# An eight-core hybrid layer: new issue orders and merged operations in its linear recurrence

### What is the reference?

```python
# forget gate, per direction:
f = lb + (1.0 - lb) * sigmoid(z);  log_f = log(f);  k = 1.0 - f
# S_t = diag(f_t) S_{t-1} + k_t outer v_t, o_t = S_t^T q_t, chunkwise:
b = cumsum(log_f)                            # within a chunk
o_inter = einsum(q * exp(b), S)
a = causal(q * exp(b) . k * exp(-b));  o_intra = a @ v
S = exp(b_last) * S + einsum(k * exp(b_last - b), v)
# both directions, 4 heads of 128:
o_h = o_fwd + o_bwd
o_h = o_h * rsqrt(mean(square(o_h), axis=-1) + RMS_EPS) * hg_norm_gain
o_h = o_h * silu(g_h)
y = concat([o_a, o_h]) @ w_out + b_out
r = ALPHA * x + y
r = (r - mean(r)) * rsqrt(var(r) + LN_EPS) * ln_gain + ln_bias
```

### What does the change do?

The loop of each engine is split into one for the forward and one for the backward direction, with its own order in each. On DVE the scan of unit `n + 2` and the products of `n + 1` now stand ahead of the states of `n`; on ACT the gate of `n + 2` comes first and the decay exponentials of `n + 1` after it; on PE the gate's projection comes ahead of the transposes and the outputs. In the backward direction the square comes ahead of the exponentials, the output gate's projection is that of `n - 1`, and the product that writes `OH` is made one step later. The reciprocal root of the RMS norm is no longer an exponential of its own: its logarithm is added to that of the gate (`addlog`), and one exponential serves both. The two halves of an output tile share a two-bank tile and one residual operation. A small DVE product of the LayerNorm becomes two small ACT operations, and the running totals lie in longer rows, which drops a copy per unit. GpSimd's first LayerNorm product stands between its two state products. The gate's logarithm is computed in place, in `X`, and the two decay exponentials swap their buffers and their order.

```diff
-    BKV, BY1 = PV[0][:, 0, :], PV[0][:, 1, :]
+    BY = PV[0]
     BT, BA = PV[1][:, 0, :], PV[1][:, 1, :]
     BV, BO = PR[0][:, :], PR[1][:, :]
+    def bkv(n):
+        return PV[0][:, 0, :] if n < 20 else BV
...
-    TOT = [[A(f"tot{d}{h}", [128, 10], F32) for h in range(4)] for d in range(2)]
+    TOT = [[A(f"tot{d}{h}", [128, 41], F32, at=4 * C_ID + 192 * (4 * d + h)) for h in range(4)] for d in range(2)]
...
             def vblk(T):
+                b = 1 if T in (1, 3) else 0
...
+                    e.wait_ge(S["vvh"], T if T > 4 else T - 1)
+                block8(PR[b][:, :], lambda k: XT[:, T // 4, k, (T % 4) * 128:(T % 4) * 128 + 128], lambda k: W[0][:, k, :], S["pvh"])
...
-            for n in range(-2, 45):
...
+                for half in range(2):
+                    w = W[4] if half == 0 else W[1]
+                    for c in range(8):
+                        lhs = OA[:, c, t:t + 128] if c < 4 else OH[(k // 4) % 2][:, c - 4, tl * 128:tl * 128 + 128]
+                        e.matmul(BY[:, half, :], lhsT=lhs, rhs=w[:, c, :], start=(c == 0), stop=False)
+                    ins = e.matmul(BY[:, half, :], lhsT=ONES16[0:1, :], rhs=BO16[0:1, half * 512:half * 512 + 512], start=False, stop=True)
+                ins.then_inc(S["pY"], 1)
+            for n in range(-2, 20):
+                z, o = n + 2, n - 1
+                zblk(z)
+                if n >= 0:
+                    tmat(n)
+                    vblk(4 + n)
+                else:
+                    vblk(2 * n + 4)
+                    vblk(2 * n + 5)
+                if o >= 0 and unit(o)[3]:
+                    omat(o)
+                if z < 20 and unit(z)[3]:
+                    qhblk(z)
+                if n >= 0:
+                    kvmat(n)
+            for n in range(20, 45):
                 z, o, k = n + 2, n - 1, n - 29
-                here = 0 <= n < 40
-                if 0 <= o < 40 and unit(o)[3]:
-                    omat(o)
-                if here:
-                    tmat(n)
+                bo = 20 <= o < 40 and unit(o)[3]
                 if z < 40:
                     zblk(z)
-                if here:
+                if n < 40:
+                    tmat(n)
+                if o < 40 and unit(o)[3]:
+                    omat(o)
+                if bo:
+                    ghblk(o)
+                if n < 40:
                     kvmat(n)
-                if z < 20 and unit(z)[3]:
-                    qhblk(z)
-                if n < 0:
-                    vblk(2 * n + 4)
-                    vblk(2 * n + 5)
-                if here and n < 20:
-                    vblk(4 + n)
-                if here and n >= 20 and unit(n)[3]:
-                    ghblk(n)
-                if 20 <= o < 40 and unit(o)[3]:
+                if bo:
                     ssmat(o)
                 if 0 <= k < 16:
-                    yhalf(k, 0)
-                    yhalf(k, 1)
+                    ytile(k)
...
+            def fgate(z):
+                d, g, h, local = unit(z)
+                x = X[z % 2][:, 1:513]
+                e.wait_ge(S["pz"], z + 1)
+                if z >= 2:
+                    e.wait_ge(S["vke"], z - 1)
+                e.activation(out=x, in_=BZ, func=AF.Exp, scale=-1.0, bias=dc(D_NZ + 4 * d + h)).then_inc(S["ae"], 1)
+                e.wait_ge(S["ae"], z + 1)
+                e.activation(out=x, in_=x, func=AF.Ln, bias=dc(D_ONE)).then_inc(S["al1"], 1)
+                e.wait_ge(S["al1"], z + 1)
+                e.activation(out=SIG[z % 2][:, :], in_=x, func=AF.Exp, scale=-1.0).then_inc(S["asg"], 1)
+                e.wait_ge(S["asg"], z + 1)
+                e.activation(out=x, in_=SIG[z % 2][:, :], func=AF.Ln, scale=dc(D_OML + 4 * d + h), bias=dc(D_LB + 4 * d + h)).then_inc(S["alf"], 1)
...
+            def decay(u):
+                d, g, h, local = unit(u)
+                e.wait_ge(S["vsu"], u + 1)
+                e.activation(out=X[u % 2][:, 1:513], in_=Y1[u % 2][:, :], func=AF.Exp, scale=-1.0 if d == 0 else 1.0).then_inc(S["akx"], 1)
+                if local:
+                    e.wait_ge(S["akx"], u + 1)
+                    e.activation(out=Y1[u % 2][:, :], in_=Y1[u % 2][:, :], func=AF.Exp, scale=1.0 if d == 0 else -1.0).then_inc(S["aqx"], 1)
...
+            def square(o):
+                x = loc(o) - 16
+                e.wait_ge(S["vo"], x)
...
+            def meansq(o):
+                x = loc(o) - 16
+                e.wait_ge(S["pSS"], x)
+                e.activation(out=RS[:, :], in_=BA, func=AF.Ln, scale=1.0 / 128.0, bias=dc(D_RE)).then_inc(S["alns"], 1)
...
+            def oscale(o):
+                x = loc(o) - 16
+                e.wait_ge(S["vad"], x)
+                e.activation(out=GE[o % 2][:, :], in_=GE[o % 2][:, :], func=AF.Exp, scale=-1.0).then_inc(S["ags"], 1)
+            def moments(k):
+                v = MV[k % 2]
+                e.wait_ge(S["vag"], k + 1)
+                e.activation(out=v[:, 14:15], in_=v[:, 13:14], func=AF.Ln, bias=dc(D_LE)).then_inc(S["alnv"], 1)
+                e.activation(out=v[:, 16:17], in_=v[:, 12:13], func=AF.Identity, scale=-1.0).then_inc(S["amn"], 1)
+                e.wait_ge(S["alnv"], k + 1)
+                e.activation(out=v[:, 14:15], in_=v[:, 14:15], func=AF.Exp, scale=-0.5).then_inc(S["arsv"], 1)
+                e.wait_ge(S["arsv"], k + 1)
+                e.wait_ge(S["amn"], k + 1)
+                e.activation(out=v[:, 15:16], in_=v[:, 16:17], func=AF.Identity, scale=v[:, 14:15]).then_inc(S["anm"], 1)
...
+            for n in range(-2, 20):
+                z, u, o = n + 2, n + 1, n - 1
+                fgate(z)
+                if n >= 0:
+                    ket(n)
+                if u >= 0:
+                    decay(u)
+                if o >= 0 and unit(o)[3]:
+                    ofevac(o)
+                if z < 20 and unit(z)[3]:
+                    qevach(z)
+            for n in range(20, 46):
                 z, u, o, k = n + 2, n + 1, n - 1, n - 30
...
+                bo = 20 <= o < 40 and unit(o)[3]
+                if z < 40:
+                    fgate(z)
+                if n < 40:
+                    ket(n)
+                if o == 19:
+                    ofevac(o)
+                if bo:
+                    square(o)
+                if u < 40:
+                    decay(u)
+                if bo:
+                    ogate(o)
                 if 0 <= k < 16:
+                    moments(k)
+                if bo:
+                    meansq(o)
                 if 0 <= k < 16:
+                    rnorm(k)
+                if bo:
+                    oscale(o)
...
-                e.wait_ge(S["vps"], n + 1)
-                if d == 0:
-                    e.tensor_copy(out=tt[:, 0:1], in_=tt[:, 8:9]).then_inc(S["vca"], 1)
-                else:
-                    e.tensor_copy(out=tt[:, 8:9], in_=tt[:, 0:1]).then_inc(S["vca"], 1)
+            def kprod(u):
+                e.wait_ge(S["akx"], u + 1)
+                if u >= 2:
+                    e.wait_ge(S["pT"], u - 1)
+                    if loc(u - 2) > 0:
+                        e.wait_ge(S["pA"], loc(u - 2))
+                e.scalar_tensor_tensor(out=KE[u % 2][:, :], in0=SIG[u % 2][:, :], scalar=1.0, in1=X[u % 2][:, 1:513],
+                                       op0=ALU.subtract, op1=ALU.mult).then_inc(S["vke"], 1)
...
+            def addlog(o):
+                x = loc(o) - 16
+                e.wait_ge(S["alns"], x)
+                e.wait_ge(S["agl"], x)
+                e.scalar_tensor_tensor(out=GE[o % 2][:, :], in0=RS[:, :], scalar=0.5, in1=GE[o % 2][:, :],
+                                       op0=ALU.mult, op1=ALU.add).then_inc(S["vad"], 1)
...
+            def oprod(o):
+                _, g, h, _ = unit(o)
+                x = loc(o) - 16
+                e.wait_ge(S["vgt2"], x)
+                if 4 - g >= 2 and h == 0:
+                    e.wait_ge(S["pY"], 4 * (3 - g))
+                e.scalar_tensor_tensor(out=OH[(4 - g) % 2][:, h, :], in0=O32[o % 2][:, :], scalar=cc(C_GAIN + h), in1=GE[o % 2][:, :],
+                                       op0=ALU.mult, op1=ALU.mult).then_inc(S["voh"], 1)
+            def resid(k):
+                v, b = MV[k % 2], LNB[k % 4]
+                e.wait_ge(S["pY"], k + 1)
+                e.wait_ge(S[f"xn{k % 4}"], 16 * (k // 4 + 1))
+                e.scalar_tensor_tensor(out=b[:, :].rearrange("p (a c) -> p a c", a=2), in0=b[:, :].rearrange("p (a c) -> p a c", a=2), scalar=ALPHA,
+                                       in1=BY[:, :, :], op0=ALU.mult, op1=ALU.add).then_inc(S["vr"], 1)
...
+            for n in range(-2, 20):
+                z, u = n + 2, n + 1
+                if n >= 0:
+                    scored(n)
+                scan(z)
+                if n >= 0:
+                    vevac(4 + n)
+                if u >= 0:
+                    kprod(u)
+                    qprod(u)
+                if n >= 0:
+                    state(n)
+                else:
```

(154 more changed lines are left out.)

242 lines of the change are left out of this document (43 added, 199 removed).

### Where does the old version spend its time?

How to read it: one execution, slowest core, us unless ns; L and a number is a source line. 1 busy time by engine, 2 the same in 40 slices (tenths; PEclk the granted TensorE clock), 3 DMA queues, 4 the chain that set the end, 5 groups by cost and what they waited for, 6 DMA issues and landing times.

```text
span 662.2 us, 11921 instructions; the slowest of 8 cores (656.2 to 662.2 us)
## 1 busy us (share of the span) xinstructions
PE 516.9 (78%) x3488; PEld 242.8 (37%) x3488; DVE 475.9 (72%) x840; ACT 422.7 (64%) x679; POOL 194.3 (29%) x142
## 2 busy tenths in 40 slices
PE   0889699889987667888888875676887879787791
PEld 0334244445444323444444432233333333343230
DVE  1223068998989866777777776687789888888572
ACT  2345387787876345776777765688877677765331
POOL 6000003221222310033222230021105644456577
PEclk9989899999998798999999998688899798798796
DMA  9999939520315840000000009001101122112233
GB/s 134 155 184 183 199 89 184 112 104 9 113 58 120 124 68 1 1 1 1 1 2 1 2 1 187 6 1 64 65 2 63 65 96 97 65 64 97 96 132 123
DMA packets 29663, 50.81 MB, mean 77 GB/s; under 512 B 1440, under 2 KB 23584, under 8 KB 29472
## 3 DMA queue, kind: packets, MB, share of 16 engines
q0 software_dynamic: 19808, 17.83, 19.8%
q1 hardware_dynamic: 9792, 32.22, 14.3%
HBM read 56.86 MB, written 8.39 MB: 99 GB/s over the span
## 4 chain that ended last, share of the span: by engine, by line
ACT 27%; PE 23%; DVE 22%; issue 16%; DMA 5%; POOL 3%; ACTq 1%; DVEq 1%; another core or an unknown queue 1%; POOLq 0%
PE pr L215 11%; DMA xt<-xT 5%; ACT y L622 4%; DVE y L774 4%; PE ps L215 4%; ACT sig L624 3%; ACT x L620 3%; ACT x L626 3%; DVE rb L721 2%; DVE p L713 2%; PE pr L448 2%; ACT x L582 2%; PE pv L289 2%; DVE y L789 2%; ACT px L546 2%
## 5 line engine op out<-in xcount | busy, mean ns | idle before, releaser
L215 PE MATMUL ps<-xt,w 128*128 128x512 bf16 x576 | 149.4, 406 | 0.2 <-ACT x L620 0.2
L215 PE MATMUL pr<-xt,w 128*128 128x512 bf16 x384 | 94.3, 393 | 4.8 <-DMA w<-w_in 4.8
L934 POOL TENSOR_TENSOR rb<-tg,rb 128x512 f32<-128x512 f32 x16 | 30.3, 1895 | 186.5 <-DVE rb L721 186.5
L215 PEld LDWEIGHTS ps<-xt,w 128*128 128x128 bf16 x576 | 54.7, 103 | 62.9 <-issue 15.2
L980 POOL TENSOR_TENSOR s<-yr,cm 128x384 bf16<-128x384 f32 x32 | 26.5, 828 | 166.8 <-DVE yr L819 166.8
L215 PE MATMUL pr<-w,xs 128*128 128x512 bf16 x160 | 39.4, 411 | 21.8 <-DMA w<-w_in 17.2
L995 POOL TENSOR_TENSOR lnb<-lnb,lnp 128x1024 f32<-128x1024 f32 x16 | 41.2, 2577 | 50.7 <-ACT lnb L653 50.7
L721 DVE RECIPROCAL rb<-pv 128x256 f32<-128x256 f32 x32 | 55.8, 1745 | 0.0
L976 POOL TENSOR_SCALAR s<-yc,cm 128x128 bf16<-128x128 f32 x32 | 39.0, 1219 | 54.6 <-ACT cm L590 54.6
L215 PEld LDWEIGHTS pr<-xt,w 128*128 128x128 bf16 x384 | 35.1, 100 | 47.8 <-issue 12.9
L546 ACT ACTIVATE px<-ps 128x928 f32<-128x928 f32 (+1 forms) x48 | 46.5, 970 | 7.9 <-PE ps L265 7.9
(11 more groups left out here) (112 smaller groups left out, 1074.6 us busy)
## 6 DMA issues: line engine op xcount, KB each, us to landing
stg<-tab SPq DMA_DIRECT2D x12, 896.0 KB, 5.1
w<-w_in POOLq DMA_DIRECT2D x8, 1024.0 KB, 14.5
lnb<-xN SPq DMA_DIRECT2D x16, 512.0 KB, 3.4
out<-lnb SPq DMA_DIRECT2D x16, 512.0 KB, 2.6
xt<-xT POOLq DMA_DIRECT2D x4, 1024.0 KB, 30.0
xt<-xT POOLq DMA_DIRECT2D x4, 512.0 KB, 11.7
w<-w_out POOLq DMA_DIRECT2D x2, 1024.0 KB, 15.1
vx<-vx SPq DMA_DIRECT2D x16, 120.0 KB
```

The lines of the kernel that those rows point to most:

```text
L215: ins = e.matmul(out, lhsT=lhs(k), rhs=rhs(k), start=(k == 0), stop=(k == 7))
L934: e.tensor_tensor(out=RB[u % 2][:, :], in0=TG[u % 3][:, :], in1=RB[u % 2][:, :], op=ALU.mult).then_inc(S["gpr"], 1)
```

### How fast was the old version?

| | before |
|---|---|
| time of the profiled execution | 663.77 us |
| its span on the slowest core | 662.2 us |
| PE busy (matmuls) | 516.9 us, 78% |
| DVE busy | 475.9 us, 72% |
| ACT busy | 422.7 us, 64% |
| POOL busy | 194.3 us, 29% |
| attention: first gate of the recurrence (L622) starts at | 236.5 us |
| last gate (L622) starts at | 585.5 us |
| first decay exponential (L582) of two forward steps in succession starts at | 299.66 and 307.33 us |
| copy of a running total (L798, DVE), mean | 0.154 us |
| 355 to 375 us: PE, DVE, ACT busy, granted clock | 17.03, 15.66, 15.67 of 20 us, 1.00 |
| 515 to 560 us: PE, DVE, ACT busy, granted clock | 37.65, 39.99, 32.93 of 45 us, 0.85 |
| 600 to 662 us: PE, DVE, ACT, POOL busy, clock | 40.78, 35.28, 20.89, 40.62 of 62 us, 0.83 |

### What happened to the run time?

The kernel now needs 3.2% less time.

The changed kernel took 642.96 us (median; 641.79 us at best), the kernel before 662.21 us in the same comparison. The ratio is 0.968, with a 95% interval of 0.962 to 0.975: about 21 us, or 3.2%, faster. The medians here are over all executions; the ratios leave out those slower ones in which the cores of one die showed a lower granted clock than the others. The profiled execution spans 640.2 us on its slowest core.

A forecast was written before the change was run, and what follows sets the result against it. After 236 us a loop across engines bounds each step, ScalarE its spine forward; VectorE is busy 39.99 of 45 us in backward tile steps. Terms sum to about 36 us, cut to 31 for overlaps: 630.5 us, range 612 to 648.

The forecast's parts named there:

- the 5 us taken off for overlaps: Whole kernel: estimates count overlaps as perfect, so the terms' sum of about 36 us was forecast as 31 us.
- The forward loop: Forward steps: next gate runs during the scan, step falls from 7.67 to 6.9 us; sixteen full units save about 12 us.
- The backward steps with tiles: Backward direction with output tiles: VectorE relieved, step falls from 13 to 12 us, saving 11 to 12 us over eleven steps.
- The steps without tiles: Backward steps without output tiles: about 1 us saved each, 5 us in all.
- The halo units: Eight halo units of both directions: some 4 us saved together.
- The end: Last output tiles: merged residual and single statistics shorten the 17 us, later output product gives part back; 3 us saved.
- The danger named: Whole kernel: TensorE gets its lower clock more often and the later output product lengthens the tail, 667 us; slower 0.04.

### Why was the prediction right about the time, and where its terms were not?

The main cause of the measured 21 us is the new order. With the forward order alone put back the kernel was 13 us slower than the changed one. With the backward order put back, all merged operations kept and the output gate's projection left one unit later, it was 25 us slower, which is more than the whole gain: a step with an output tile then took 14.4 us, where the kernel before had about 13.5 and the changed one 11.7. So the merged operations give no gain without the order; which of the parts kept made that kernel slower than the old one is not shown. The merging of the RMS norm with the gate is a second cause, together with the order: with the order kept and the RMS exponential made apart again, the kernel lost 10 us.

The time, 642.96 us, fell into the range, 12.5 us above the value named, and about two thirds of the forecast gain came. That the total is no further off is in part luck: two terms had the wrong sign, and the 5 us taken off for overlaps took up part of that without a cause in the trace.

- **The forward loop: right.** The prediction named ScalarE's wait for the scan and took 6.9 us for a step in place of 7.67. It measured 7.0 us, and the forward gates came 13.7 us closer together, where 14 were forecast. The predicted loop, in which the next gate waits until the key product has read its buffer, ends every second step, at 6.70 us; the other one, of 7.38 us, ends with TensorE, whose scores, values, outputs, query and state matmuls stand ahead of the next projection.
- **The backward steps with tiles: right in size, partly by luck, and wrong in what bounds them.** The prediction read the old step as 13 us and took 12 us from VectorE's busy time, 11 to 12 us in all. The old step was 13.5 us and the new one 11.66. The eight steps from the gate of unit 31 to that of unit 39 gave 13.4 us, and the stretch from there to the last sum of the two directions gave 1.5 us back: 11.9 us. The chain of waits does not show VectorE setting the pace. It shows a loop from one gate projection to the next: gate and evacuation of the transposes on ScalarE, then state matmuls, mean square and tile on TensorE. With GpSimd's order put back, TensorE's wait for GpSimd was gone, this loop was 11.68 us long and the step no shorter. The clock did not make the gain: tile steps of the old kernel at a granted clock of 1.00 took 13.3 to 13.7 us too.
- **The steps without tiles: too large.** 5 us were forecast, 3.3 us came.
- **The halo units: wrong for the backward ones.** Of the 4 us forecast for the eight halo units of both directions, 3.3 us came in the forward four (they count in the forward sum above), but the backward four, at 2 us their half, lost 2.8 us. The term took the saving as the same at either clock. The new order put the projection into one loop with gate, evacuation and state matmuls. At a granted clock of 1.00 such a step took 6.24 us, against 6.46 in the old order; at 0.50, where the projection took 3.43 us, it took 8.12 us, while a halo step of the old order took 6.47 us at 0.50 as well. On the slowest core the last two of the four backward steps were the slow ones, at 0.67 and 0.50. So order and clock make the loss together.
- **The end: the step that failed.** The prediction took 3 us off. From the last sum of the two directions to the end it grew by 5.6 us, from 43.1 to 48.7. Most of it is the merged residual, which the prediction counted as a saving only. One operation over both banks lets TensorE begin no half of the next tile until VectorE has read the whole of this one, 1.55 us of idle time per tile, and the last four tiles came at 5.9 us instead of the 4.8 us that GpSimd needs. With the halves apart again the pace was 4.8 us, this stretch was 44.8 us, and the span averaged over the eight cores fell by 3.4 us. The later output product starts 9.7 us after the sum, where it started 6.2 us after it; the prediction priced it as a part of a gain. Moved back alone, it started 1.4 us sooner, the stretch was 48.3 us, and the kernel was 3 us slower, so its share in the 5.6 us is not shown to be more than 0.4 us.

The terms add up to 36 us. The measured stretches of the slowest core add up to 22 us. Backward halo (4.8 us) and end (8.6 us) are 13.4 us of the difference, and the steps without tiles another 1.7 us.

The danger named was that TensorE, packed more densely, would be granted its lower clock more often, for 667 us. Over the whole kernel the opposite came: the mean granted clock of the slowest core rose from 0.922 to 0.944, and over those eight steps with output tiles from 0.91 to 0.98. From 240 to 380 us it was 1.00, with TensorE busy 125.7 of 140 us (116.0 before); it fell after 385 us, where TensorE was busy 2.13 of 5 us. The Trainium skill, in "TensorE: Matmul & The Clock Gate", part 1, says that the clock follows how busy the engine has been of late; by that rule, the trace agrees.

### What carries over to other kernels?

When a loop passes through several engines, count it as a loop: write down, for the new order, every path that returns to the same operation one or two steps later, through buffers too, and look for the second longest; twice in this case a loop that was cut or relieved only showed the next one, 0 to 0.6 us shorter. Look also at which loops pass through TensorE's matmuls: such a step grew from 6.24 to 8.12 us here when the granted clock fell from 1.00 to 0.50, where the old one stayed at 6.5 us. An operation merged across two buffers also merges their releases, which is free in a steady state that waits elsewhere and paid where the pipeline runs empty. Judge a reordering and the merges that come with it together: here the kernel that kept the merges in nearly the old order was slower than the one without either.

### What did the hardware show that had not been expected?

Two VectorE operations with two inputs in SBUF, and a small one, were stretched beside GpSimd's LayerNorm operations. The output product takes 0.73 us, but the last one took 1.65 us and ended 0.54 us after GpSimd's operation, in the changed kernel's timelines:

```profile
600.02 2.34 POOL L1110 TENSOR_TENSOR lnb<-lnb,lnp 128x1024 f32<-128x1024 f32 x1
```

```profile
601.25 1.65 DVE L945 SCALAR_TENSOR_TENSOR oh<-o,cst,ge 128x512 bf16<-128x512 f32 x1
```

In the kernel before, the key product ran beside GpSimd in each of its last eight steps, from 501 us on, and took 1.2 to 1.6 us, where it takes 0.69 us elsewhere; a LayerNorm product of one column took 2.19 us beside a GpSimd operation, and 0.16 us without one. The Trainium skill, in "SBUF — State Buffer", section "SBUF: two separate sides", calls the pair of ports that the two engines share an exclusive lock, held for the whole instruction. The trace agrees: the operation ended only after GpSimd's, and its 1.65 us are the 1.11 us that were left of that one and 0.54 us more. How much of the gain in the tile steps comes from fewer such meetings was not measured apart.

After 4.71 us without work, at 603.16 us, TensorE ran four matmuls of the last tiles in 1.86 us, at a granted clock of 0.50, and four of the same shape in 1.04 us from 606.73 us on, at 1.00.
